# A 1-core stack of six mixer and MLP stages: remainders split at stage borders, matrix-memory order, recurrent end by token tile

**Trace summary.** How to read it: one execution, slowest core, us unless ns; L and a number is a source line. 1 busy time by engine, 2 the same in 40 slices (tenths; PEclk the granted TensorE clock), 3 DMA queues, 4 the chain that set the end, 5 groups by cost and what they waited for, 6 DMA issues and landing times. The chain is left out here.

```text
span 3003.5 us, 55702 instructions
## 1 busy us (share of the span) xinstructions
PE 2779.6 (93%) x24704; PEld 2286.3 (76%) x24704; DVE 1694.3 (56%) x2625; ACT 1145.2 (38%) x1895; POOL 194.0 (6%) x261
## 2 busy tenths in 40 slices
PE   5998878999989988889899999988999999989999
PEld 3773458989964488889499898866898997446898
DVE  3438367566542388887365554576554553565554
ACT  3235334334310355553243433534433332144432
POOL 2221210000000000000000000000000000200000
PEclk9998889999999999999999999988999999999999
DMA  9335653555523000000345555533355554414454
GB/s 288 97 112 187 232 188 117 181 191 195 178 94 112 15 18 3 4 4 4 137 173 196 165 172 183 187 107 140 112 171 184 166 189 141 162 57 140 130 180 140
DMA packets 258169, 409.31 MB, mean 136 GB/s; under 512 B 18648, under 2 KB 111209, under 8 KB 257801
## 3 DMA queue, kind: packets, MB, share of 16 engines
q1 hardware_dynamic: 253832, 392.50, 38.4%
q0 software_dynamic: 4096, 13.25, 1.8%
HBM read 400.68 MB, written 2.95 MB: 134 GB/s over the span
## 5 line engine op out<-in xcount | busy, mean ns | idle before, releaser
L352 DVE TENSOR_TENSOR ring_parts<-ring,arena_parts 128x2048 fp32r<-128x2048 f32 x270 | 598.4, 2257 | 283.5 <-ACT arena_parts L345 281.1
L345 ACT CAST arena_parts<-ring 128x2048 fp32r<-128x2048 f32 x270 | 495.4, 1885 | 515.7 <-PE psum L2862 229.5
L2862 PE MATMUL psum<-arena_parts 128*128 128x256 f32 x2816 | 512.4, 285 | 2.4 <-DVE arena_parts L577 1.5
L2862 PEld LDWEIGHTS psum<-arena_parts 128*128 128x128 f32 x2816 | 443.5, 194 | 3.7 <-DVE arena_parts L577 2.5
L2862 PE MATMUL psum<-arena_parts,ring_parts 128*128 128x256 f32 x1408 | 400.6, 284 | 0.0
L389 PE MATMUL psum<-arena_parts 128*128 128x512 f32 x1024 | 325.7, 392 | 2.0 <-DVE arena_parts L577 2.0
L2862 PEld LDWEIGHTS psum<-arena_parts,ring_parts 128*128 128x128 f32 x1408 | 272.7, 194 | 0.0
L1906 PE MATMUL psum<-arena_parts 128*128 128x512 f32 x768 | 236.8, 389 | 0.0
L389 PEld LDWEIGHTS psum<-arena_parts 128*128 128x128 f32 x1024 | 193.1, 189 | 42.7 <-DVE arena_parts L577 2.7
L389 PE MATMUL psum<-ring_parts,arena_parts 128*128 128x512 f32 x560 | 218.9, 391 | 0.0
L1891 PE MATMUL psum<-arena_parts 128*128 128x256 f32 x896 | 163.3, 285 | 4.4 <-DVE ring_parts L352 4.4
(11 more groups left out here) (505 smaller groups left out, 5201.5 us busy)
## 6 DMA issues: line engine op xcount, KB each, us to landing
ring<-in_mlp_w SPq DMA_DIRECT2D x48, 2048.0 KB, 8.3
ring<-in_ada_w SPq DMA_DIRECT2D x24, 2048.0 KB, 8.0
ring<-in_ffn_pre_w_gu SPq DMA_DIRECT2D x44, 1024.0 KB, 7.3
ring<-in_ffn_post_w_gu SPq DMA_DIRECT2D x44, 1024.0 KB, 7.1
ring<-in_ffn_pre_w_down SPq DMA_DIRECT2D x8, 2048.0 KB, 7.9
ring<-in_xmem_wkv SPq DMA_DIRECT2D x8, 2048.0 KB, 8.2
ring<-in_ffn_post_w_down SPq DMA_DIRECT2D x8, 2048.0 KB, 7.9
ring<-in_ab_w_in SPq DMA_DIRECT2D x7, 2048.0 KB, 14.2
```

The lines of the kernel that those rows point to most:

```text
L345: nc.scalar.copy(high_view(name)[:, k, :], raw_view(name)[:, k, :]).then_inc(*up(act, ("high", name, h)))
L352: nc.vector.tensor_tensor(low_view(name)[:, k, :], raw_view(name)[:, k, :], high_view(name).bitcast(F32)[:, k, :], ALU.subtract)\
L2862: ins = nc.tensor.matmul(psum[:, b, 256 * j:256 * j + 256], s[:, k, at:at + P], x_parts[q][:, k, :], start=(k == 0 and i == 0), stop=(k == ...
```

**Timings so far.**

- median of 3 runs: 3009.36 us (3007.57 to 3017.36)
- the profiled execution: 3005.27 us, its span 3003.5 us
- PE busy: 2779.6 us (93%)
- DVE busy: 1694.3 us (56%)
- ACT busy: 1145.2 us (38%)
- POOL busy: 194.0 us (6%)
- HBM read: 400.68 MB, 134 GB/s over the span
- mean granted TensorE clock: 0.964 of full speed

**Task.**

```python
# matrix memory (per head, forward and backward, 4 chunks of 128 tokens)
s = einsum('bhtd,bhsd->bhts', qc, kc) * d_mat
num = einsum('bhts,bhse->bhte', s, vc) + w_inter[..., None] * einsum('bhtd,bhde->bhte', qc, c_st)
h = num / maximum(abs(den), exp(-m_t))[..., None]
...
# RWKV inputs, after modulate(x) = rms_norm(x) * (1 + scale) + shift
xx = centred_shift(h) - h
xr, xw, xk, xv, xa, xg = h[None] + xx[None] * mu[:, None, None, :]
g = sigmoid(xg @ g1) @ g2
...
y = readout(...) @ w_o              # end of the recurrent mixer
x = x + gate * y
x = x + gate * (square(relu(modulate(x) @ w1)) @ w2)
x = x + 0.5 * ((silu(gate) * up) @ w_down)        # SwiGLU, twice per later block
```

**Patch.**

- Matrix memory: next head's scores after chunk 0, its decay factors in chunks 0 and 1, its masks in chunks 0 and 1 with the scaled keys between them; the two high parts of the first output slab are made after chunks 2 and 3 of the last head, and both remainders after the last chunk.
- RWKV input: latent rows are transposed inside the context MLP's last product (into other PSUM banks), and shifted and mixed for the gate before that product ends; the context rows are transposed between the halves of the r projection, the second gate product follows r.
- End of the recurrent mixer: the last product and the additions go by token tile.
- Borders of the other stages: of the remainders made at a border, one half slab moves from between the two column halves to behind the first row tile.
- Stick-breaking attention: 6 memory products ahead of the first scores, then 5 per pair, 3 ahead of the transposes and 2 behind.

```diff
         def norm_bank(key, b):
-            return b + 4
+            return b if key == "L1a" else b + 4
...
-        def norm_out_dve(dve, key):
+        def norm_out_dve(dve, key, split=None):
             stage(dve, "norm")
...
                     continue
+                if k == 4 and split is not None:
+                    low_dve(dve, split, 1)
+                    stage(dve, "norm")
                 src_ = psum[:, norm_bank(key, b), 256 * (k % 2):256 * (k % 2) + 256]
...
                     values(n - 2)
-                    fill(pe, queue, each)
+                    fill(pe, queue, each - each // 2)
                 if 1 <= n <= pairs:
                     turn(n - 1)
+                if n >= 2:
+                    fill(pe, queue, each // 2)
...
                             fill(pe, queue, 1)
-                    if j == 1 and h < 3:
+                    if j == 0 and h < 3:
                         ml_scores_pe(pe, h + 1)
...
                                              bias=mlY[:, z, 128:129] if j else 0.0).then_inc(*up(act, ("ml", "size", i, z)))
-                        if j in (1, 2) and z and h < 3:
-                            decay(h + 1, j - 1)
-                    if h == 3 and j < 2:
-                        ab_out_high_act(act, 0, j)
+                        if j in (0, 1) and z and h < 3:
+                            decay(h + 1, j)
+                    if h == 3 and j > 1:
+                        ab_out_high_act(act, 0, j - 2)
                         stage(act, "ml")
...
                 h, j = divmod(i, 4)
-                if j == 0:
-                    for z in range(2):
-                        w = mlW[h % 2][:, z, :].rearrange("p (t s) -> p t s", t=4)
-                        pool.wait_ge(*when(("ml", "E", h, z)))
-                        nc.gpsimd.tensor_tensor(w, w, mask[z].unsqueeze(1).to_broadcast([P, 4, P]), ALU.mult)\
-                            .then_inc(*up(pool, ("ml", "masked", h, z)))
+                if j < 2:
+                    w = mlW[h % 2][:, j, :].rearrange("p (t s) -> p t s", t=4)
+                    pool.wait_ge(*when(("ml", "E", h, j)))
+                    nc.gpsimd.tensor_tensor(w, w, mask[j].unsqueeze(1).to_broadcast([P, 4, P]), ALU.mult)\
+                        .then_inc(*up(pool, ("ml", "masked", h, j)))
                 for z in range(2 if j < 3 else 0):
...
                         t, i, b = ORDER[z][j], 4 * h + j, 4 + z + 2 * (j % 2)
-                        if h == 3 and z == 0 and j >= 2:
-                            ab_out_low_dve(dve, 0, j - 2)
-                            stage(dve, "ml")
                         dve.wait_ge(*when(("ml", "P full", i, z)))
...
             dve.wait_ge(*latest(dve))
+            for half_ in range(2):
+                ab_out_low_dve(dve, 0, half_)
+            stage(dve, "ml")
...
-        def gated_rows_dve(dve, name, tiles, banks, gates, tags, norm={}):
+        def gated_rows_dve(dve, name, tiles, banks, gates, tags, norm={}, split=None):
...
                     gated_row_dve(dve, name, n, t, rows_bank(name, n, i, tiles, banks), gates)
+                    if split is not None and i == 0:
+                        low_dve(dve, split, n)
                     if n and t in norm:
...
                 else:
+                    if (name, n, g) == ("mlp0c", 1, 3):
+                        norm_turn_pe(pe, "L1a")
+                        stage(pe, "mlp")
                     for t in range(2):
...
         mixed = (area(4096, 8, 512), area(14336, 8, 512))
+        g_mixed = area(11264, 8, 256)
         v_rows = (area(20480, 4, 512), area(2560, 4, 512))
...
+        def mixed_at(i):
+            return mixed[i % 2] if i else g_mixed
+
         def mix_width(m):
...
             stage(pool, "rw")
-            pool.wait_ge(*when(("mlp0c_down", "added", 1, 3)))
+            pool.wait_ge(*when(("mlp0c_down", "full", 1, 3)))
             nc.gpsimd.dma_start(w2_sb, a["rw_w2"][0].rearrange("z r d -> (z r) d"))\
...
                     s = shifted[:, 2 * k:2 * k + 2, :].rearrange("p a b -> p (a b)")
-                    nc.vector.scalar_tensor_tensor(mixed[i % 2][:, k, 0:w], s[:, 0:w], colr("mu", 8 * MU[m] + k),
+                    nc.vector.scalar_tensor_tensor(mixed_at(i)[:, k, 0:w], s[:, 0:w], colr("mu", 8 * MU[m] + k),
                                                           hT[:, k, 0:w], ALU.mult, ALU.add).then_inc(*up(dve, ("rw", "mixed", i)))
+            def rows(n, i):
+                gated_row_dve(dve, "mlp0c_down", n, 2 + i, rows_bank("mlp0c_down", n, i, (2, 3), UP_BANKS), gates_m)
+
+            rows(0, 0)
+            rows(0, 1)
+            norm_out_dve(dve, "L1a")
             shift(0)
             mix(0)
+            rows(1, 0)
+            rows(1, 1)
+            norm_tile_dve(dve, "C1a", 0)
+            mix(1)
             norm_tile_dve(dve, "C1a", 1)
-            mix(1)
             norm_out_dve(dve, "C1a")
...
+        def gate_pe(pe):
+            pe.wait_ge(*when(("sig g", 1)))
+            pe.wait_ge(*when(("dma", "g2a")))
+            pe.wait_ge(*when(("dma", "g2b")))
+            for f in range(8):
+                b = 2 + f // 2
+                if f % 2 == 0:
+                    pe.wait_ge(*bank(b, ("g2", b)))
+                o = psum[:, b, 256 * (f % 2):256 * (f % 2) + 256]
+                nc.tensor.matmul(o, g2_sb[:, 0, P * f:P * f + P], sc2[:, 0, 0:256], start=True, stop=False)
+                ins = nc.tensor.matmul(o, g2_sb[0:32, 1, P * f:P * f + P], sc2[0:32, 0, 256:512],
+                                       start=False, stop=True)
+                if f % 2:
+                    ins.then_inc(*up(pe, ("g2", "full", b)))
+
         def proj_pe(pe):
...
                 pe.wait_ge(*when(("rw", "mixed", i)))
-                x_, w = mixed[i % 2], mix_width(m)
+                x_, w = mixed_at(i), mix_width(m)
                 if m in "wag":
...
                    also(("rw", "mix used", i), (name, "full", j))
-                    if m == "g":
-                        norm_turn_pe(pe, "C1a")
-                        stage(pe, "proj")
...
                         also(("used", slab_at[("rw_" + m, n, 0)]), ("rw_" + m, "full", n, 3))
+                        if (m, n) == ("r", 0):
+                            norm_turn_pe(pe, "C1a")
+                            stage(pe, "proj")
                     also(("rw", "mix used", i), ("rw_" + m, "full", 1, 3))
+                    if m == "r":
+                        gate_pe(pe)
                 else:
...
             order = [(n, k, t) for n in range(2) for k in range(6) for t in range(2)]
-            order += [(n, k, t) for k in (6, 7) for n in range(2) for t in range(2)]
+            order += [(n, 6, t) for n in range(2) for t in range(2)] + [(n, 7, t) for t in range(2) for n in range(2)]
             for n, k, t in order:
...
+            halves = [(slab_name, h) for slab_name in split for h in range(2)]
+            cut = len(halves) - (1 if split and split[-1][0] != name else 0)
             stage(dve, "add")
...
                     also(("read", (name, n, i)), (name, "added", n, i))
+                    if (n, i) == (1, 0):
+                        for slab_name, h in halves[cut:]:
+                            low_dve(dve, slab_name, h)
                     if n and norm is not None:
                         norm_tile_dve(dve, norm, i)
-                        stage(dve, "add")
+                    stage(dve, "add")
                 if n == 0:
-                    for slab_name in split:
-                        for h in range(2):
-                            low_dve(dve, slab_name, h)
+                    for slab_name, h in halves[:cut]:
+                        low_dve(dve, slab_name, h)
                     stage(dve, "add")
...
                                              psum[:, 4 + t, :].rearrange("p (f t) -> p f t", f=4)).then_inc(*up(dve, ("read", ("gatedT", t))))
+            stage(dve, "stick")
+            for i in range(2):
+                n = sb_units[i]["keys"]
+                nc.vector.memset(sc[:, i, n:n + 1], 1.0).then_inc(*up(dve, ("sb", "end column", i)))
             low_dve(dve, memory_slabs[1], 1)
...
             stage(dve, "stick")
-            for i in range(2):
-                n = sb_units[i]["keys"]
-                nc.vector.memset(sc[:, i, n:n + 1], 1.0).then_inc(*up(dve, ("sb", "end column", i)))
             for i in range(16):
...
             mlp_pe(pe, "mlp0c", c_parts, (2, 3), "C0m")
-            norm_turn_pe(pe, "L1a")
             proj_pe(pe)
...
             even_gate_pe(pe, mem[0])
-            pair_pe(pe, "sb", sb_units, (), mem[0], 6)
+            fill(pe, mem[0], 6)
+            pair_pe(pe, "sb", sb_units, (), mem[0], 5)
             rows3_pe(pe, "sbg_out", out_parts, KT, D, [4, 5, 6, 7], key="sbg_out")
...
             mlp_act(act, "mlp0c")
-            for n in range(2):
-                for t in range(2):
-                    squares_act(act, "C1a", "mlp0c_down", n, t)
```

(34 more changed lines are left out.)

**After the run.** The edit saved 1.3% of the run time.

The changed kernel takes 2972.1 us (median; 2969.9 to 2973.9) against 3008.5 us before, 36 us faster. The ratio, estimated from the single executions and not from the two medians (these give 0.9879), is 0.9873 with a 95% interval of 0.9852 to 0.9894; the ratios further down are estimated in the same way. The profiled execution took 2969.91 us, its span is 2968.1 us (3003.5 before), its mean granted clock 0.968 (0.964 before).

A forecast was written before the change was run, and what follows sets the result against it. TensorE, busy 93% of the span with unchanged products, was the bound; only its idle stretches and lower-clock time could shrink. 6 + 1 + 12 + 3.5 + 2 + 2.5 = 27 us, less 2, gave 2984 us, range 2973 to 2998.

The forecast's parts named there:

- RWKV input: Idle 10.38 us before the first mix: 9 us gained, plus 3 us from the first projection and later mixes; 12 us.
- Queued products in the attentions: Stick-breaking attention: six products ahead of the first scores and the split fill take 2.5 us of 8.9 us of waits.
- Six products ahead of the first scores: Stick-breaking attention: counted with the split fill as taking part of the 8.9 us of waits, 2.5 us for both.
- Matrix memory: Output slab's cast two chunks later, when the slab has landed: 6 us, plus 1 us from waits for scaled keys.
- the keys: Matrix memory: waits for scaled keys, 5.9 us, lie ahead of the same slab landing, so only 1 us counted.
- Borders: End of the recurrence 3.5 us, after the second MLP 2 us, near nothing at the other borders.
- The other side: Half slab delays each of seven borders by 2.28 us, 16 us, and transfers take back half of 27 us: 3012 us.
- later transfers: Deduction from the summed gain of 27 us: 2 us for what later transfers take back.

The follow-up runs named there:

- the borders alone: All border edits together (end of recurrent mixer, behind the second MLP, half slab at other borders) made in the kernel before: 2993.1 us against 3009.6, ratio 0.9943.

**Why the prediction missed its range on the fast side.**

The forecast was 2984 us, 2973 to 2998, with a gain of 25 us; measured were 2972.1 us, 0.9 us below the range, and a gain of 36 us. The direction held. The kernel got faster because TensorE, which is busy for 93% of the span with an unchanged set of products, stood idle 30 us less, and was busy 5 us less for the same work at a mean granted clock of 0.968 in place of 0.964. In the two profiled executions 13.0 us of the lead arise at the RWKV input, 10.2 in the two attentions with queued products, 8.1 up to the end of the matrix memory's output product and 4.9 at the end of the recurrent mixer and behind the second MLP. The largest miss is in the attentions, with 7.7 us more than forecast.

**RWKV input (forecast 12 us, 9 from the wait and 3 behind it): right, and a little low.** The wait of 10.38 us ahead of the first projection is gone as a whole, where the forecast left 1.5 us of it, and the projection itself takes 7.29 us in place of 10.03. With the latent rows transposed and mixed early and the gate product moved, and nothing else changed, the kernel took 2998.4 us against 3009.5, and the trace gains 13.1 us there, as the changed kernel does (13.0). It is the largest single stretch. The projection's 2.7 us are the clock's: the same 32 products, once behind a pause of 10 us with a granted clock of 0.72, once behind busy time with 1.00; over the whole stage it was 0.96 before and 0.99 after. The Trainium skill (TensorE: Matmul & The Clock Gate, "What's actually happening") says that the throttled state is the default and activity releases it; the trace agrees, with 0.72 behind the pause and 1.00 behind busy time.

**Queued products in the attentions (forecast 2.5 us, for the stick-breaking attention alone): the step that failed.** The forecast priced the split of the queued products where the summary of the change named it, and overlooked that the edited line stands in a helper that also runs the causal attention of the last block, with two queued products per pair. There the changed kernel gains 5.6 us, which the forecast had at nothing, and in the stick-breaking attention 4.6 us: 10.2 us against 2.5. With the split alone the kernel took 2996.7 us against 3009.5, and the trace places 6.3 us in the causal attention and 7.6 us in the stick-breaking one, where none of the other single edits moved the causal attention's length by more than 1.2 us. The mechanism: TensorE turned the probabilities at once and then waited for ScalarE's copy of them; with half the queued products behind the transposes it works through that wait (in the causal attention from 5.4 us in nine waits to 1.1 us in two).

**Six products ahead of the first scores: forecast as part of the gain, in fact a cost.** Without them, and with six in place of five per pair, the stretch around the stick-breaking attention took 165.87 us, with them 171.63 us (176.2 before; 176.1 to 176.3 in kernels with nothing changed there). That this stretch is 5.8 us shorter is shown by the traces; the times, 2967.2 us against 2972.1, agree, but the intervals of their ratios overlap. Placed ahead, the products meet a wait of 3.2 us for their own slab's remainder and of 2.0 us for their bank.

**Matrix memory (forecast 7 us): too high, and near the 8.1 us of the traces by luck.** The forecast took the 6 us of TensorE's wait at the cast as gone, because two chunks later the output slab would have landed. It had not: the cast still waits 6.47 us. TensorE's last product of the recurrence starts 18.1 us earlier, and then TensorE waits 10.3 us for the remainder of the same slab. The slab's landing, at 393.2 us against 397.4, sets the end of the stage, and the forecast named that for the keys only. Scores, decay factors and masks of the next head made earlier, alone, gave 3005.4 us, and the casts and remainders of the slab made later, alone, 3007.9, against 3009.5 for the kernel before, both with intervals that hold 1. Counted from the landing, the traces separate the edit from the rest: from the start of the first cast to the merge behind the recurrence it takes 23.5 us in the kernel before and in all others that leave the casts where they were, 20.3 with the late casts alone, 19.6 in the changed kernel. So the edit gave 3.9 us where 7 were forecast. The other 4.2 of the 8.1 us are the slab's earlier landing. In the seven kernels with the casts in their old place it landed at 395.1 to 397.4 us and once at 404.0; in the changed kernel at 393.2, and in the changed kernel without the six products ahead, whose code is the same up to there, at 401.1. With 7.9 us between two executions of the same code, the runs don't show that the edit made it land earlier.

**Borders (forecast 5.5 us at the end of the recurrent mixer and behind the second MLP, near nothing elsewhere): the first right, the second too low.** With the recurrent mixer's last product and additions by token tile, the remainders behind the second MLP between the row tiles, and nothing else changed, the kernel took 3001.4 us against 3009.7; its trace gains 5.8 us at these two borders, the times 8.4. At the others half a slab's remainder, 2.28 us, moves behind the first row tile, and the forecast weighed it only against the pause of 1.8 to 1.9 us that it fills. What it did not see is that VectorE was late: the whole remainders, 4.49 us for the last two halves, ran on past the moment when the first row tile was ready, so taking one half out let the addition start 2.2 us sooner. With that edit alone the kernel took 3001.5 us against 3009.7 (ratio 0.9973, 0.9958 to 0.9988), and TensorE's waits for scaled rows fell by 3.7 us; where the rest of the 8.2 us comes from is not shown. In the changed kernel's trace the other borders show only 0.9 us of lead, though these waits are 3.2 us shorter at the same five borders, so the size of this gain stays open.

**The other side (3012 us, each of seven borders held up by its half slab): no border showed it.** The half slab moves at five borders, not seven, and TensorE waits less or the same at each. The forecast also deducted 2 us for later transfers, and no trace shows them taken by transfers; the changed kernel lost 1.7 us in the RWKV recurrence, where no edit is and TensorE's waits are the same line by line.

By medians the single parts gave 11.1 (RWKV input), 12.8 (split), 4.1 and 1.7 (matrix memory), 8.4 and 8.2 us (borders), 46.3 us in sum (about 51 by the ratios), where the changed kernel without the six products ahead is 42.4 us faster than the kernel before. So they add up nearly, and 36.4 us is that less 6 us, about what the six products cost in their stretch. Where the last 4 us (8 by the ratios) overlap stays open.

**What to carry to other kernels.**

Before pricing an edit in a helper, list every stage that calls it and price it in each, whatever the change is said to be for. Independent products queued to hide a wait gained here when they stood on both sides of a step whose result another engine must copy, and cost time ahead of everything, where their own operands weren't ready. An engine's instruction that shows no idle time ahead of it may itself be late: compare its start with the moment its input was full before judging what moved work costs there; and where a wait ends with a transfer's landing, work moved off it shows up again behind it, and the stretch is best timed from the landing.

**What the runs showed of the hardware.**

The same code, with the same waits, does not take the same time: the stretch from the first preparation product of the RWKV mixer to its first output product took 394.2 us in the kernel before, 395.9 us in the changed one and 398.3 us with the borders alone. TensorE did its 10572 products there in 349.8, 351.4 and 354.1 us of busy time, so the whole difference is in the products' own length. Over most of its second half the windows view gives (window; then PE's busy time and that of the other engines; then the granted clock), first for the kernel before, then with the borders alone:

```profile
1240.00:1435.00 195.00, 175.81 (x5501) 168.77 (x5498) 157.77 (x370) 93.50 (x278) 17.43 (x17) 1.00 0.03 9
```

```profile
1240.00:1435.00 195.00, 175.82 (x5364) 168.77 (x5360) 155.91 (x363) 91.95 (x271) 16.77 (x16) 0.97 0.02 4
```

The granted clock is 1.00 in one and 0.97 in the other, with a busy time that is equal to 0.01 us, but 137 products fewer done in it. The Trainium skill (TensorE: Matmul & The Clock Gate, "What's actually happening") notes, of a kernel's start, that how many products run slow differs between runs of one kernel; here the difference lies deep inside the kernel and amounts to 4 us, as much as some of the edits. ScalarE's wait of 8.66 us for the slab, with no other ScalarE instruction in it while the recurrence needed one, agrees with what the Trainium skill says on the same page under "Architectural detail", that ScalarE's queue is strictly first in, first out.
